# Last two doubling levels of a triangular inverse: upper blocks made directly, with the factors exchanged

**Profile.** One profiled execution on the slowest core, in us unless ns is written; L12 is line 12 of the kernel. 1 busy time (PEld: TensorE's weight loads), 2 busy tenths in 40 slices (PEclk: granted clock), 3 DMA queues, 4 the chain that ended last, 5 costly groups with the idle time before them and its releaser, 6 DMA issues.

```text
span 1091.1 us, 19039 instructions
## 1 busy us (share of the span) xinstructions
PE 1079.2 (99%) x7650; PEld 982.9 (90%) x7650; DVE 636.7 (58%) x1144; ACT 565.8 (52%) x892; POOL 685.0 (63%) x359
## 2 busy tenths in 40 slices
PE   8999999999999999999999999999999999999997
PEld 7999999998898988888899999999988979888886
DVE  6788579355655652445558877793647545324454
ACT  7645854434656544444464567644346554444443
POOL 4886758627684447755477858685278544586442
PEclk9999999999999999999999999999999999999999
DMA  7544545624653655555555545556265355556553
GB/s 293 174 156 136 178 142 163 175 82 155 194 164 131 207 193 183 187 191 189 177 175 169 165 136 171 147 163 155 73 198 191 102 178 187 182 186 193 187 182 113
DMA packets 63335, 183.33 MB, mean 168 GB/s; under 512 B 18576, under 2 KB 19088, under 8 KB 63248
## 3 DMA queue, kind: packets, MB, share of 16 engines
q1 hardware_dynamic: 47936, 172.48, 48.9%
q10 hardware_dynamic: 15312, 9.64, 3.3%
HBM read 179.47 MB, written 2.62 MB: 167 GB/s over the span
## 4 chain that ended last, share of the span: by engine, by line
PE 94%; DVE 2%; DMA 2%; ACT 1%; issue 0%; POOL 0%; SPq 0%; DVEq 0%; POOLq 0%; ACTq 0%
PE psum L525 22%; PE psum L527 21%; PE psum L526 21%; PE psum L554 12%; PE psum L555 6%; DMA sb_raw<-weights 2%; PE psum L699 1%; PE psum L739 1%; PE psum L1128 1%; PE psum L919 1%; PE psum L912 1%; PE psum L794 1%; PE psum L629 1%; PE psum L722 1%; DVE sb_low L422 0%
## 5 line engine op out<-in xcount | busy, mean ns | idle before, releaser
L422 POOL TENSOR_TENSOR sb_low<-sb_raw,sb_high 128x1024 fp32r<-128x1024 f32 x257 | 626.5, 2453 | 313.6 <-ACT sb_high L412 299.4
L412 ACT ACTIVATE sb_high<-sb_raw 128x1024 fp32r<-128x1024 f32 x322 | 340.2, 1061 | 379.5 <-DMA sb_raw<-weights 344.5
L525 PE MATMUL psum<-sb_h_both,sb_high 128*128 128x256 f32 x1096 | 311.3, 284 | 0.4 <-DVE sb_ff L2353 0.4
L527 PE MATMUL psum<-sb_h_both,sb_low 128*128 128x256 f32 x1096 | 309.6, 283 | 0.0
L526 PE MATMUL psum<-sb_h_both,sb_high 128*128 128x256 f32 x1096 | 308.7, 282 | 0.0
L525 PEld LDWEIGHTS psum<-sb_h_both,sb_high 128*128 128x128 f32 x1096 | 207.0, 189 | 2.1 <-DVE sb_ff L2353 0.8
L526 PEld LDWEIGHTS psum<-sb_h_both,sb_high 128*128 128x128 f32 x1096 | 206.8, 189 | 0.1
L527 PEld LDWEIGHTS psum<-sb_h_both,sb_low 128*128 128x128 f32 x1096 | 205.6, 188 | 0.0
L554 PE MATMUL psum<-sb_h_both,sb_high 128*128 128x512 f32 x544 | 191.8, 394 | 0.0
L555 PE MATMUL psum<-sb_h_both,sb_low 128*128 128x256 f32 x544 | 152.1, 280 | 0.0
L422 DVE TENSOR_TENSOR sb_low<-sb_raw,sb_high 128x1024 fp32r<-128x1024 f32 x65 | 94.2, 1449 | 83.3 <-ACT sb_high L412 83.0
(11 more groups left out here) (326 smaller groups left out, 1764.5 us busy)
## 6 DMA issues: line engine op xcount, KB each, us to landing
sb_raw<-weights SPq DMA_DIRECT2D x322, 512.0 KB, 3.5
sb_pre_gain<-pre_gains ACTq DMA_DIRECT2D x6, 512.0 KB, 4.7
sb_post_gain<-post_gains ACTq DMA_DIRECT2D x6, 512.0 KB, 4.8
sb_kx<-mem SPq DMA_DIRECT2D x2, 512.0 KB, 4.7
sb_x<-x SPq DMA_DIRECT2D x1, 1024.0 KB, 10.8
t_dram<-sb_sq ACTq DMA_DIRECT2D x4, 256.0 KB, 2.9
out<-sb_x SPq DMA_DIRECT2D x4, 256.0 KB, 2.1
m_dram<-sb_m ACTq DMA_DIRECT2D x8, 64.0 KB, 2.1
```

What stands on the lines that cost most here:

```text
L412: nc.scalar.activation(high[:, n % HIGHS, :], raw[:, n % RAWS, :], ACT.Copy).then_inc(high_ready, 1)
L422: eng.tensor_tensor(low[:, k, :], raw[:, k, :], high[:, n % HIGHS, :].bitcast(F32), ALU.subtract).then_inc(low_ready[k], 1)
L525: pe.matmul(out, a[0], b[0], start=start, stop=False, **kw)
L527: return pe.matmul(out, a[1], b[0], start=False, stop=stop, **kw)
```

**Starting point.**

| what | value |
|---|---|
| time, median of 3 runs (lowest to highest) | 1092.61 us (1092.46 to 1093.58) |
| span of the profiled execution | 1091.1 us |
| TensorE matmuls busy | 1079.2 us, 99% |
| VectorE / ScalarE / GpSimd busy | 636.7 / 565.8 / 685.0 us |
| chain of work that ended last | PE 94%, DVE 2%, DMA 2%, ACT 1% |
| a weight piece's high part on ScalarE (L412), mean | 1061 ns |
| a weight piece's low part on VectorE (L422), mean | 1449 ns |

**Task.**

```python
m = jnp.where(strict, jnp.einsum('bhnid,bhnjd->bhnij', k_beta, k) * decay, 0.0)
a_mat = m + jnp.eye(C, dtype=jnp.float32)
rhs = jnp.concatenate([v_beta, k_beta * jnp.exp(g_cum)[..., None]], axis=-1)
sol = lax.linalg.triangular_solve(a_mat, rhs, left_side=True, lower=True, unit_diagonal=True)
```

**Modification.** At the level of 32, `tmt` and its place in `t_low` are made for the first pair of blocks only. The upper block is made by a matmul of its own, with `prod` as the stationary operand and `t_up` as the moving one, and ScalarE negates it while copying. At the level of 64, `tmt` and `t_low` are not made; the upper block is made in the same way. All transposes of the two levels are gone. At the level of 64, the 8 heads of a half share one bank: even heads go to rows 64 to 127, odd heads to rows 0 to 63. The 16 memory steps are placed as 2, 3, 4, 4, 3.

```diff
                 for hf in range(2):
                     pe.wait_ge(*dve_gdn.at(layer, ("mt", 32, hf)))
-                    by_pair(("tmt", 32, hf), (dve_gdn, ("t_low", 32, hf)), lambda o, n, g, i, first, second: pe.matmul(
+                    by_pair(("tmt", 32, hf), (dve_gdn, ("t_low", 32, hf)), (0,), lambda o, n, g, i, first, second: pe.matmul(
                         o[second:second + BLOCK, n * BLOCK:(n + 1) * BLOCK], at_rows(t_up, second, g, i, second), at_rows(prod, second, g, i, 0), start=True, stop=True))
-                memory_steps(3)
+                    by_pair(("t_up", 32, hf), (act_gdn, ("t_up", 32, hf, 0)), range(2), lambda o, n, g, i, first, second: pe.matmul(
+                        o[first:first + BLOCK, n * BLOCK:(n + 1) * BLOCK], at_rows(prod, second, g, i, 0), at_rows(t_up, second, g, i, second), start=True, stop=True))
+                memory_steps(4)
+
+                def by_side(what, reader, act):
+
+                    o = claim(what, reader, narrow)
+                    for n in range(8):
+                        g, i = 2 * what[2] + n // 4, n % 4
+                        rows, at = 64 * (1 - i % 2), (n // 4 * 2 + i // 2) * 64
+                        mm = act(o[rows:rows + 64, at:at + 64], g, i)
+                    mm.then_inc(pe_gdn.sem, mark(pe_gdn, what))
+
                 for hf in range(2):
                     pe.wait_ge(*dve_gdn.at(layer, ("t_low", 32, hf)))
-                    for p in range(2):
-                        what = ("t_up", 32, hf, p)
-                        o = claim(what, (act_gdn, what), narrow)
-                        for n in range(8):
...
-                            tr = pe.transpose(o[0:BLOCK, n * BLOCK:(n + 1) * BLOCK], at_rows(t_low, second, g, i, first), ident[second:second + BLOCK, second:second + BLOCK])
...
-                    for g in (2 * hf, 2 * hf + 1):
-                        what = ("mt", 64, g)
...
-                    memory_steps(2)
-                for g in range(4):
-                    what = ("tmt", 64, g)
...
-                memory_steps(2)
-                for g in range(4):
-                    what = ("t_up", 64, g)
...
-                        tr = pe.transpose(o[0:64, i * 64:(i + 1) * 64], t_low[64:P, g, i, 0:64], ident[64:P, 64:P])
...
-                memory_steps(2)
+                    by_side(("mt", 64, hf), (dve_gdn, ("mt", 64, hf, 1)), lambda o, g, i: pe.matmul(
+                        o, m_up[0:64, g, i, 64:P], t_low[0:64, g, i, 0:64], start=True, stop=True))
+                memory_steps(4)
+                for hf in range(2):
+                    pe.wait_ge(*dve_gdn.at(layer, ("mt", 64, hf, 1)))
+                    pe.wait_ge(*act_gdn.at(layer, ("t_up", 32, hf, 1)))
+                    by_side(("t_up", 64, hf), (act_gdn, ("t_up", 64, hf, 1)), lambda o, g, i: pe.matmul(
+                        o, prod[64:P, g, i, :], t_up[64:P, g, i, 64:P], start=True, stop=True))
+                memory_steps(3)
```

More of the change, by code:

```diff
@@ L844, in _, with by_pair @@
                 narrow = (0, 1, 4, 5, 6)
-                def by_pair(what, reader, act):
+                def by_pair(what, reader, pairs, act):
                     o = claim(what, reader, narrow)
@@ L850, in by_pair @@
                         g, i = 2 * what[2] + n // 4, n % 4
-                        for p in range(2):
+                        for p in pairs:
                             last_one = act(o, n, g, i, 2 * BLOCK * p, 2 * BLOCK * p + BLOCK)
@@ L859, in _ @@
                 for hf in range(2):
-                    by_pair(("mt", 32, hf), (dve_gdn, ("mt", 32, hf)), lambda o, n, g, i, first, second: pe.matmul(
+                    by_pair(("mt", 32, hf), (dve_gdn, ("mt", 32, hf)), range(2), lambda o, n, g, i, first, second: pe.matmul(
                         o[second:second + BLOCK, n * BLOCK:(n + 1) * BLOCK], at_rows(m_up, first, g, i, second), at_rows(t_low, first, g, i, first), start=True, stop=True))
@@ L869, in _ @@
+                memory_steps(4)
[6 more added lines that the diff above has]
+                    mm.then_inc(pe_gdn.sem, mark(pe_gdn, what))
                 for hf in range(2):
                     pe.wait_ge(*dve_gdn.at(layer, ("t_low", 32, hf)))
-                    for p in range(2):
-                        what = ("t_up", 32, hf, p)
-                        o = claim(what, (act_gdn, what), narrow)
-                        for n in range(8):
-                            g, i, first = 2 * hf + n // 4, n % 4, 2 * BLOCK * p
-                            second = first + BLOCK
-                            tr = pe.transpose(o[0:BLOCK, n * BLOCK:(n + 1) * BLOCK], at_rows(t_low, second, g, i, first), ident[second:second + BLOCK, second:second + BLOCK])
-                        tr.then_inc(pe_gdn.sem, mark(pe_gdn, what))
@@ L895, in _ @@
-                memory_steps(2)
-                for g in range(4):
-                    what = ("t_up", 64, g)
-                    o = claim(what, (act_gdn, what), narrow)
-                    pe.wait_ge(*dve_gdn.at(layer, ("t_low", 64, g)))
-                    for i in range(4):
-                        tr = pe.transpose(o[0:64, i * 64:(i + 1) * 64], t_low[64:P, g, i, 0:64], ident[64:P, 64:P])
-                    tr.then_inc(pe_gdn.sem, mark(pe_gdn, what))
-                memory_steps(2)
+                    by_side(("mt", 64, hf), (dve_gdn, ("mt", 64, hf, 1)), lambda o, g, i: pe.matmul(
+                        o, m_up[0:64, g, i, 64:P], t_low[0:64, g, i, 0:64], start=True, stop=True))
@@ L908, in solve @@
                     o = claim(what, (dve_gdn, ("v_new", g)), range(3))
-                    pe.wait_ge(*act_gdn.at(layer, ("t_up", 64, g)))
+                    pe.wait_ge(*act_gdn.at(layer, ("t_up", 64, g // 2, 1)))
                     pe.wait_ge(*dve_gdn.at(layer, ("v_tok" if g < 2 else "rhs", g)))
@@ L1558, in _ @@
                 for hf in range(2):
-                    for p in range(2):
-                        what, first = ("t_up", 32, hf, p), 2 * BLOCK * p
+                    for p in (1, 0):
+                        first = 2 * BLOCK * p
                         copy(t_up[first:first + BLOCK, 2 * hf:2 * hf + 2, :, first + BLOCK:first + 2 * BLOCK],
[L1562 to L1565, removed]
+                             bank(("t_up", 32, hf))[first:first + BLOCK, 0:256].rearrange("p (g h n) -> p g h n", g=2, h=4),
+                             pe_gdn, ("t_up", 32, hf), act_gdn, ("t_up", 32, hf, p), 2, scale=-1.0)
+                for hf in range(2):
+                    for odd in range(2):
+                        rows = 64 * (1 - odd)
+                        copy(t_up[0:64, 2 * hf:2 * hf + 2, odd::2, 64:P],
+                             bank(("t_up", 64, hf))[rows:rows + 64, 0:256].rearrange("p (g h n) -> p g h n", g=2, h=2),
+                             pe_gdn, ("t_up", 64, hf), act_gdn, ("t_up", 64, hf, odd), 2, scale=-1.0)
                 if layer == 0:
@@ L2185, in _ @@
                     dve.wait_ge(*pe_gdn.at(layer, ("tmt", 32, hf)))
[L2186 to L2198, removed]
+                    rows = slice(BLOCK, 2 * BLOCK)
+                    V.tensor_scalar(t_low[rows, 2 * hf:2 * hf + 2, :, 0:BLOCK], blocks(("tmt", 32, hf), rows), -1.0, None, ALU.mult)\
+                        .then_inc(dve_gdn.sem, dve_gdn.mark(("t_low", 32, hf)))
+                for hf in range(2):
+                    dve.wait_ge(*pe_gdn.at(layer, ("mt", 64, hf)))
+                    for odd in range(2):
+                        rows = 64 * (1 - odd)
+                        V.tensor_copy(prod[64:P, 2 * hf:2 * hf + 2, odd::2, :], bank(("mt", 64, hf))[rows:rows + 64, 0:256].rearrange("p (g h n) -> p g h n", g=2, h=2))\
+                            .then_inc(dve_gdn.sem, dve_gdn.mark(("mt", 64, hf, odd)))
                 for g in range(2):
```

**Forecast.** TensorE was taken to bound the changed stretch. Less work saves 3.0 us, giving 1089.6; overlap, at three chances in five, 3.8 more, giving 1085.8. Predicted 1086.7 us, range 1085.2 to 1090.2.

**After the run.** The edit saved 0.59% of the run time.

The changed kernel takes 1085.46 us (median of four runs, 1084.84 to 1088.10) against 1092.53 us before: 7.07 us less, a ratio of 0.9941 with a 95% interval of 0.9927 to 0.9955.

What follows compares the result with a forecast made beforehand.

Steps and rivals of the forecast that it cites:

- TensorE sets the time there: Layer 1, last two doubling levels: TensorE busy all 14.63 us, so an instruction removed there shortens the kernel unless a wait appears.
- the ratio 0.56 of the 32-wide ones: Alternating `tmt` 32 records take 19 ns, transposes 34; same ratio would cut 64-wide matmuls from 4.36 to 2.4 us per layer.
- The open step: 64-wide matmuls that read the same rows overlap when only output columns alternate: 3.8 us in all, three chances in five.
- The work that is gone: Small blocks per layer fall from 7.72 to 6.64 us, plus two gaps fewer: 1.5 us saved per layer, 3.0 in all.
- The mis-sized term: Level of 32: `tmt` with one pair priced 2 x 0.54 us, like the transposes; new `t_up` 1.20, like the old pair.
- the case without overlap: 64-wide matmuls still run one behind the other: 3.0 us saved in all, kernel at 1089.6 us.
- its sum with overlap: Saved work, 3.0 us, and alternation of 64-wide matmuls, 3.8 more: kernel at 1085.8 us.
- The gaps: Each small block between wide matmuls opens a gap; two gaps of 0.2 us fewer per layer.
- The way to a slower kernel: Serial matmuls, both hand-overs waiting behind a 1.45 us weight piece: 5.8 us over two layers, 1095.4 us; slower 0.04.

**Why the prediction was right, and where it was off.**

**Main cause.** The kernel took 7.07 us less, and two parts of nearly equal size made it. One is overlap on TensorE: neighbouring 64-wide matmuls whose results go to different halves of the output partitions run at the same time. With all 64-wide results sent to one half and all else as in the change, the kernel took 1088.53 us instead of 1085.46 (the old kernel beside them 1092.42 and 1092.53), and the stretch from the first small block to the solve 12.69 us per layer instead of 10.84. The other part is work that is gone, 14.43 to 12.69 us per layer: the 64-wide transposes (1.01 us), at the level of 32 the transposes and half of `tmt` against the new product (2.06 to 1.85), one block of `mt` 64 instead of two (0.15), and two interruptions of the wide matmuls (0.36). The old kernel, with its transposes kept and the alternation added, took 1088.55 us against 1091.90, so each part brings about half by itself: 3.35 us by overlap alone, 3.89 by less work alone, 7.07 together.

**What bounds it.** The prediction held that TensorE sets the time there and that VectorE's and ScalarE's savings count for nothing. That was right: after the change TensorE is busy for 11.05 of 11.05 us in that stretch, and twice 3.59 us there account for the 7.07 measured.

**The overlap.** The prediction gave three chances in five that alternating the output columns alone lets 64-wide matmuls overlap, with the ratio 0.56 of the 32-wide ones, 3.8 us in all. This was right in kind and size: `t_up` 64 needs 1.08 us to the next start where the product before needed 2.01, a ratio of 0.54, and the alternation was worth 1.85 us per layer, 3.7 in all. The open step, that matmuls on the same rows overlap, shows in the records: two start 6 or 7 ns apart, a pair every 58 ns, where single ones start every 58 ns. That 0.56 fitted so well is in part luck. It set the 32-wide products against the 32-wide transposes, taken to stay on one block; but those come from two blocks of rows, eight after eight, and by their starts the two sequences overlap a little. Between products the 32-wide ratio is 0.50: a record every 31 to 32 ns alone, a pair every 31 to 32 ns. For the 64-wide ones the pace gives 0.50 too, and the edges of the block make 0.54 of it.

The Trainium skill, "TensorEngine Tiling (Array Packing)", section Key Properties, says that tiles of the array work independently and can load weights and multiply in parallel; the trace agrees for two tiles that share their rows, with weight loads and matmuls of a pair each 6 to 7 ns apart.

**The work that is gone.** The prediction gave 1.5 us per layer for it; 1.74 were measured with the overlap taken out. The mis-sized term is the level of 32. The prediction let it save nothing, 2.28 us before and after: `tmt` with one pair and the new `t_up` for the old `tmt` and its transposes. From start to start the old blocks took 1.13 + 0.93 = 2.06 us and the new one 1.85, because the first records of `t_up` start before the last of `tmt`. Two smaller terms were off because the prediction summed the lengths of blocks, each with the tail of its last matmul, which the next block covers: `mt` 64 in one block instead of two saved 0.15 us (2.15 to 2.00, without overlap) where nothing was counted, and the 64-wide transposes gave 1.01 us and not 1.08. Of the 1.2 us by which the predicted 1086.7 us was too high, 0.9 was the allowance for the case without overlap, since its sum with overlap was 1085.8. The rest is these terms, 0.6 us over two layers, less a little by which the overlap and the gaps fell short of their price.

**The gaps.** Two interruptions of the wide matmuls fewer per layer were priced at 0.2 us each; the change gained 0.36 us for both. In the other direction it is more: two interruptions added to the changed kernel, each cutting an overlapping block in two, cost 0.34 us each in layer 0. The Trainium skill, "TensorEngine Tiling (Array Packing)", section Key Properties, also says that a change of the tiling mode drains TensorE. The trace agrees in direction, with 0.21 us to the first small matmul and 0.22 or 0.23 us after the first wide one, against 0.12 between wide ones; that these are drains no run shows.

**The way to a slower kernel.** The prediction's way there was that the hand-overs, `prod` before `t_up` 64 and `t_up` before the solve, wait behind a weight piece of 1.45 us on VectorE's or ScalarE's queue (1.45 is VectorE's mean; ScalarE's is 1.06). No such wait appeared, but the room is less than one such piece on VectorE, as the timeline of the changed kernel shows, VectorE copying `mt` 64 into `prod` and TensorE's next block:

```profile
761.17 1.78 DVE L2184 COPY sb_region_c<-psum 64x256 f32<-64x256 f32 x4 [2.25 <-PE psum L883]
...
763.15 1.15 PE L889 MATMUL psum<-sb_region_a,sb_region_c 64*64 64x64 f32 x32
```

The first two copies, which the first half of `t_up` 64 needs, end at 762.05 us, 1.1 us before it begins. The last ends at 762.95 us, 0.7 us before the second half begins, 0.515 us into the block. In the old kernel with the alternation added, which has two wide steps after its product and not four, TensorE did stand for about 0.19 us within the transposes for VectorE.

**What to carry to other kernels.**

Where TensorE is the bound and small matmuls use half of its rows and columns, let neighbours write to different halves of the output partitions: here that halved 64-wide blocks at no cost to the readers, which take the same number of equal copies. If a product is wanted only transposed, make it so by exchanging the operands rather than by a transpose. Price small blocks from start to start, and after making them faster look again whether the wide work between them still covers the hand-over.

**What the runs showed of the hardware that was not expected.**

- Matmuls for different output halves need not stand next to each other. With four for one half followed by four for the other, 32 records took 1.54 us, between 1.15 (in turn) and 2.08 (one half only): by the starts, the later group begins with three of the earlier one's eight records still to come. In the changed kernel the line numbers show it outright: `t_up` 32 starts at 757.37 us, before the last three of the 16 records of the same half's `tmt` 32, which start from 757.39 us on and stand ahead of it in the program. Records for different output rows did not start in program order here.
- Different output rows are not needed either, if the rows that are read differ. The 32-wide transposes of the old kernel all write output rows 0 to 31, eight from rows 32 to 63 into one bank and eight from rows 96 to 127 into another. Their starts in layer 1 fall into two sequences, 0, 40, 70, 99, 129, 157, 187, 216 ns and 135, 175, 204, 233, 263, 292, 321, 350 ns: read so, the second again begins with three of the first still to come.
- Two overlapping matmuls cost no more than one. At the level of 32, the pair that differs in rows and columns starts every 31 to 32 ns, and `tmt` with one pair only also starts a record every 31 to 32 ns: the 16 records of a half start within 496 ns, and the 32 of the old kernel within 503.
- Cutting an overlapping block of 32 records into two of 16 makes it 0.14 us longer by itself (0.61 + 0.61 against 1.08 us), beside the gaps to the wide matmuls.
